# Two-layer decoder trunk with PEER lookup: the first token block's root, reciprocal and output are moved into the second block's picks, and the last pick is dealt with in halves

## The chip, the core and the metric

One NeuronCore of a Trainium2 chip runs the whole program. The time is the device time of one execution in microseconds, taken several times; its median is the number that is forecast. Engines are named as the profile names them: PE (TensorE), PEld (its weight loads), DVE (VectorE), ACT (ScalarE), POOL (GpSimd) and SP (SyncE, which here only issues transfers).

## The reference, cut to what matters

256 tokens of 1024 features go through two layers and a final norm:

```
for l in range(2):
    x = x + gate1 * (merged_attention @ w_out[l])          # token mixers, not touched here
    h2 = rms_norm(x, norm2_g[l]) * (1 + scale2) + shift2
    x = x + gate2 * peer_ffn(h2, ...)                       # 8 heads x 16 rows of u and v for each token
return rms_norm(x, final_g)

rms_norm(x, g) = x * rsqrt(mean(x * x over features) + 1e-6) * g
```

`peer_ffn` takes 128 rows of `u` and 128 rows of `v` for each token, which are picked by that token's own scores: `act = gelu(u_row . h2)`, and the output is the sum of `gate * act * v_row`.

## The kernel before, in words

Features lie on the 128 partitions: `x` holds 8 feature chunks (k) of 256 tokens, chunk k at columns k*256. The 256 tokens are two blocks (t = 0 and 1) of 128. A layer is a stretch of weight products and attention and then a stretch of **picks**: 256 slots n, the first 128 for token block 0, the others for block 1. For each slot POOL gathers 128 rows of 8 KB (a `u` row and its `v` row for each token of the block, 1 MB in all) into a ring of 14 row buffers, `gather`, L1304 to L1316. A gather waits until PE is done with the slot that had the buffer (`slot_done`, L1313). DVE multiplies and sums each row's `u` half with h2 (`pick_dots`, L1113), ACT takes the gelu of a group of dots (`pick_gelu`), DVE multiplies by the gates (`pick_weights`), ACT makes a diagonal matrix for each slot (`pick_diag`), and PE adds diag x `v` row into the accumulator `yac` (`add_pick`, L657), in two halves w of 512 features, one PSUM bank each: `yac[:, 2*t + w, :]`. Groups are of 4 slots, and the last 16 slots of a layer go in groups of 2 and then 1. Each engine's program is in a fixed order; between engines there are only semaphores.

Token block 0 is finished early, amid the picks of block 1: ACT copies its sum out of PSUM at group 34 (L905), PE turns it to features on partitions after slot 144 (`turn`, L517), DVE adds it to `x` at group 38 (`add_half`, L1107, L1261), ACT squares it at group 40 (L909) and PE sums the squares over features into `yac[:, 1, 0:128]` after slot 168 (`ssq_half`, L505).

Token block 1 is finished behind the last slot (**the tail**). ACT loads the table of the square root (L918), ACT and DVE both wait for the last `slot_done` and copy one half each (L920, L1275), both count up `ytok_taken`, and PE's turn waits for both counts (L523). Then come 8 transposes, 8 adds by DVE in two parts (L1278), two squares by ACT (L923), 16 matmul passes of `ssq_half(L, 1)`, a root by ACT over all 256 tokens (`root`, L741), a reciprocal by DVE over all 256 (`inverse`, L935), and 8 products of `x`, gain and reciprocal by DVE over 256 tokens each (`normalised`, L940). After layer 0 this is the start of layer 1's first norm: ACT adds the shift (L752), and PE's `first_two` (L537) follows. After layer 1 it is the final norm, and SP stores all 1 MB with one transfer behind the last of the 8 products (L488 to L490).

Of the kernel before, what the change touches and what calls it, by code (L numbers as in the profile page):

```python
# [40 lines left out]
P = 128  # L41
# [116 lines left out]
assert B_MG + 14 * CH <= B_CACT and B_ADA0 + 2 * CH <= B_Y and B_CACT + D <= B_ADA and 2 * CH == ROW  # L158

B_YT0 = B_QP  # L160
B_YT1 = 0
B_SQT = B_QP

NEG = -1e30
# [34 lines left out]
def build(nc, depth, consts, stream, ada, ada_pairs, subkeys, params, xT, cB, pos, final_g, pairs, outT):  # L199
    with ExitStack() as ctx:  # L200
# [43 lines left out]
        mod_ready = sem("mod_ready")  # L244
        sq_done = sem("sq_done")
        ssq_done = sem("ssq_done")
        rms_done = sem("rms_done")
        xn_done = sem("xn_done")
        src_hi = sem("src_hi")
# [26 lines left out]
        y0T_done = sem("y0T_done")  # L276
        x0_taken = sem("x0_taken")
        sq0_done = sem("sq0_done")
        ytok_taken = sem("ytok_taken")
        yT_done = sem("yT_done")  # L280
        x1_taken = sem("x1_taken")
        sq1_done = sem("sq1_done")
# [152 lines left out]
        @block.sync  # L435
        def _(sp):
            sp.dma_start(cosT[:, :].bitcast(I32), pos).then_inc(con_in, 16)
            sp.dma_start(con[:, :], consts).then_inc(con_in, 16)
            sp.dma_start(cact, cB).then_inc(c_in, 16)

            def load(n, L, i, per):

                src = stream[nth(L, SPLITS, n, i, per), :, :]
                sp.dma_start(raw[:, n % RAW, :], src).then_inc(landed[n % RAW], 16)

            def load_next(L, n, i=0, per=4):

                sp.wait_ge(split_done, nth(L, SPLITS, n - RAW + 1, i, per))
                load(n, L, i, per)

            def load_first(k):

                for a in (k, KD + k):
                    sp.dma_start(ada_first(a), ada[a, :, :]).then_inc(first_ada_in[k], 16)

            load_first(0)
            load_first(1)
            sp.dma_start(x[:, :], xT).then_inc(x_in, 16)
            sp.dma_start(par[:, :], params[0, :, :]).then_inc(params_in, 16)
            load_first(2)  # L460
            load_first(3)
            load(0, 0, 0, 0)
            load_first(4)
            load_first(5)
            load(1, 0, 0, 0)
            load_first(6)
            load_first(7)
            load(2, 0, 0, 0)
            load(3, 0, 0, 0)
            sp.dma_start(fg[:, :], final_g).then_inc(gain_in, 16)  # L470
            sp.dma_start(col(B_SUB, 2 * CH), subkeys[0, :, :]).then_inc(subkeys_in, 16)
            for L in range(depth):
                for n in range(RAW, SPLITS):
                    load_next(L, n)
                    if L and n == M_QB:
                        sp.dma_start(col(B_SUB, 2 * CH), subkeys[L, :, :]).then_inc(subkeys_in, 16)
                if L + 1 < depth:
                    load_next(L, SPLITS)
                    load_next(L, SPLITS + 1)

                    sp.wait_ge(topk_done, (L + 1) * UNITS)
                    sp.dma_start(par[:, :], params[L + 1, :, :]).then_inc(params_in, 16)

                    rows_landed(sp, L, SLOTS - 1)
                    load_next(L, SPLITS + 2)
                    load_next(L, SPLITS + 3)

            sp.wait_ge(xn_done, (2 * depth + 1) * KD)  # L488
            sp.dma_start(outT, col(B_H, KD * T)).then_inc(out_stored, 16)
            sp.wait_ge(out_stored, 16)  # L490


        @block.tensor
        def _(pe):
# [10 lines left out]
            def ssq_half(L, t):  # L505

                for k in range(KD):
                    if t == 0 and k == 0:
                        pe.wait_ge(sq0_done, L + 1)
                    elif t == 1 and k % 4 == 0:  # L510
                        pe.wait_ge(sq1_done, 2 * L + k // 4 + 1)
                    mm = pe.matmul(yac[:, 1, t * P:(t + 1) * P], ones, col(B_SQT + k * P, P),
                                   start=(k == 0), stop=(k == KD - 1))
                if t == 1:
                    mm.then_inc(ssq_done, 1)

            def turn(L, t, source):  # L517

                for k in range(KD):
                    if t == 0 and k == 0:  # L520
                        pe.wait_ge(y0tok_taken, L + 1)
                    elif t == 1 and k % 4 == 0:
                        pe.wait_ge(ytok_taken, 2 * L + 2)  # L523
                    mm = pe.transpose(pg[:, k // 4, k % 4 * P:(k % 4 + 1) * P], col(source + k * P, P), ident)
                    if t == 1 and k % 4 == 3:
                        mm.then_inc(yT_done, 1)
                if t == 0:
                    mm.then_inc(y0T_done, 1)
# [128 lines left out]
            def add_pick(L, n):  # L657

                t = n // (SLOTS // TT)
                pe.wait_ge(diag_done, nth(L, SLOTS, n + 1))  # L660
                for w in range(2):
                    mm = pe.matmul(yac[:, 2 * t + w, :], diag(n), row(n)[:, D + w * 512:D + (w + 1) * 512],  # L662
                                   start=(n % (SLOTS // TT) == 0), stop=(n % (SLOTS // TT) == SLOTS // TT - 1))
                mm.then_inc(slot_done, 1)

            pe.wait_ge(con_in, 32)
# [64 lines left out]
        def _(act):  # L731
# [9 lines left out]
            def root(norm):  # L741

                if norm % 2 == 0 or norm == 1:
                    act.preload_act_table(ACT.Sqrt)
                act.wait_ge(ssq_done, norm)
                nc_act.activation(rms, yac[:, 1, 0:T], ACT.Sqrt, bias=eps, scale=1.0 / D).then_inc(rms_done, 1)

            def modulated(L, w):

# [76 lines left out]
            for L in range(depth):  # L826
# [72 lines left out]
                for g in range(GROUPS):  # L899
                    pick_gelu(L, g)  # L900
                    pick_diag(L, g)
                    if g == EARLY // GROUP - 2:

                        act.wait_ge(slot_done, nth(L, SLOTS, SLOTS // TT))
                        nc_act.activation(col(B_YT0, D), yac[:, 0:2, :], ACT.Copy).then_inc(y0tok_taken, 1)  # L905
                    if g == EARLY // GROUP + 4:

                        act.wait_ge(x0_taken, L + 1)
                        nc_act.activation(col(B_SQT, KD * P).rearrange("p (k t) -> p k t", t=P),  # L909
                                          token_half(x[:, :], 0), ACT.Square).then_inc(sq0_done, 1)  # L910
                    if L + 1 < depth and GROUP_OF[g][1] == SLOTS - 6:

                        act.wait_ge(slot_done, nth(L, SLOTS, SLOTS - 8))
                        act_high(act, L + 1, 0)
                        act_high(act, L + 1, 1)
                    if g % 4 == 0 and g // 4 + 1 < UNITS:
                        pick_exp(L, g // 4 + 1)
                act.preload_act_table(ACT.Sqrt)  # L918
                act.wait_ge(slot_done, nth(L, SLOTS, SLOTS))
                nc_act.activation(col(B_YT1, D // 2), yac[:, 2, :], ACT.Copy).then_inc(ytok_taken, 1)  # L920
                for w in range(2):
                    act.wait_ge(x1_taken, 2 * L + w + 1)
                    nc_act.activation(col(B_SQT + w * 4 * P, 4 * P).rearrange("p (k t) -> p k t", t=P),  # L923
# [6 lines left out]
        def _(dve):  # L930
# [4 lines left out]
            def inverse(norm):  # L935

                dve.wait_ge(rms_done, norm)
                d.link(v.reciprocal(rms, rms))

            def normalised(norm, gain, low=None):  # L940

# [225 lines left out]
            for L in range(depth):  # L1167
# [84 lines left out]
                for u in range(UNITS):  # L1252
                    unit_gates(L, u)
                    for q, g in enumerate(g for g in range(GROUPS) if GROUP_OF[g][0] // PICKS == u):
                        pick_dots(L, g)
                        if u + LOOK < UNITS:
                            if q == 0 and u + LOOK < 8:
                                scores_in(L, u + LOOK)
                            topk_part(L, u + LOOK, q)
                        pick_weights(L, g)  # L1260
                        if g == EARLY // GROUP + 2:  # L1261
                            dve.wait_ge(y0T_done, L + 1)
                            for k in range(KD):
                                ins = add_half(0, k)
                            ins.then_inc(x0_taken, 1)
                        if L + 1 < depth:
                            if GROUP_OF[g] == SHORT[0]:
                                next_mods(L + 1)
                            if GROUP_OF[g][1] == SLOTS - 4:
                                dve_low(dve, L + 1, 0)  # L1270
                                dve_low(dve, L + 1, 1)
                    d.clear()

                dve.wait_ge(slot_done, nth(L, SLOTS, SLOTS))
                v.tensor_copy(col(B_YT1 + D // 2, D // 2), yac[:, 3, :]).then_inc(ytok_taken, 1)  # L1275
                for w in range(2):
                    dve.wait_ge(yT_done, nth(L, 2, w + 1))
                    for k in range(4 * w, 4 * w + 4):  # L1278
                        ins = add_half(1, k)
                    ins.then_inc(x1_taken, 1)  # L1280
                d.clear()
            dve.wait_ge(gain_in, 16)
            normalised(2 * depth + 1, fg)


        @block.gpsimd
# [108 lines left out]
```

## Time and profile before

| | us |
|---|---|
| median of 3 runs | 1830.06 |
| lowest and highest of the 3 | 1828.57, 1831.49 |
| the profiled execution's own time | 1828.28 |
| span of the profile, first to last instruction | 1826.5 |
| mean granted TensorE clock | 0.938 |
| PE, DVE, ACT, POOL busy | 1497.6, 1348.8, 577.4, 508.5 |
| layer 0's picks end, layer 1's picks end | 919.0, 1809.5 |

The span is 1.78 us shorter than the profiled execution's time, and that one is 1.78 us under the median. Times of single steps below come from the profile, in us from the span's start.

### The profile page before, as it was taken

How to read it: one execution, taken by the hardware profiler on the slowest of the kernel's cores; microseconds unless marked ns; L12 is line 12 of the kernel's file. 1: busy time of each engine (PE TensorE's matmuls, PEld its weight loads, DVE VectorE, ACT ScalarE, POOL GpSimd, SP SyncE). 2: the span in 40 equal slices, each digit the busy share in tenths (PEclk: the TensorE clock that was granted, in tenths of full speed). 3: DMA queues.
4: the chain of work that ended last, by engine and by line, in shares of the span. 5: the costliest groups of instructions: out<-in, count | busy, mean ns of one | idle time of the engine just before them, and what ended most of it. 6: DMA issues, size and time to landing. Idle time of an engine off the chain costs nothing.

```text
span 1826.5 us, 18012 instructions
## 1 busy us (share of the span) xinstructions
PE 1497.6 (82%) x6060; PEld 894.8 (49%) x6060; DVE 1348.8 (74%) x3178; ACT 577.4 (32%) x1282; POOL 508.5 (28%) x556
## 2 busy tenths in 40 slices
PE   3999999877778787877889999997877878787886
PEld 2888986333333233333378988932333333333333
DVE  7887999767676777665568886887777676777554
ACT  3465453222121223222245654432121222221222
POOL 0000023433333333333200000253433333333340
PEclk8999999998899999899999999999999998899998
DMA  9877869999999999999957754899999999999994
GB/s 376 282 248 248 282 260 395 422 421 421 421 421 422 421 421 422 421 421 421 405 204 266 248 198 136 336 400 421 422 421 421 421 421 421 421 421 422 421 422 175
DMA packets 102909, 665.35 MB, mean 364 GB/s; under 512 B 11809, under 2 KB 11937, under 8 KB 31649
## 3 DMA queue, kind: packets, MB, share of 16 engines
q0 software_dynamic: 79488, 578.85, 77.3%
q1 hardware_dynamic: 23328, 85.35, 13.4%
q8 instruction: 48, 0.79, 0.2%
q14 instruction: 45, 0.36, 0.0%
HBM read 663.11 MB, written 1.05 MB: 364 GB/s over the span
## 4 chain that ended last, share of the span: by engine, by line
DMA 48%; PE 30%; DVE 16%; ACT 4%; issue 2%; SPq 0%; DVEq 0%; ACTq 0%
DMA big<-pairs,big 30%; DMA late<-pairs,big 17%; PE yac L662 12%; PE acc L428 10%; PE pg L428 3%; DVE big L1121 2%; DVE big L974 2%; DVE wsp L407 2%; PE acc L547 1%; DVE late L1121 1%; ACT big L819 1%; DMA big<-ada 1%; ACT wsp L399 1%; DVE big L1040 1%; ACT big L773 1%
## 5 line engine op out<-in xcount | busy, mean ns | idle before, releaser
L662 PE MATMUL yac<-big 128*128 128x512 f32 x1184 | 564.9, 631 | 129.8 <-ACT big L819 129.8
L662 PE MATMUL yac<-late,big 128*128 128x512 f32 x864 | 430.8, 653 | 121.3 <-ACT big L819 121.3
L662 PEld LDWEIGHTS yac<-big 128*128 128x128 f32 x1184 | 232.3, 201 | 455.3 <-issue 269.7
L1314 POOL DMA_INDIRECT big<-pairs,big x296 | 283.9, 959 | 504.9 <-PE yac L662 390.2
L662 PEld LDWEIGHTS yac<-late,big 128*128 128x128 f32 x864 | 175.2, 208 | 373.7 <-issue 206.3
L1314 POOL DMA_INDIRECT late<-pairs,big x216 | 203.0, 940 | 381.6 <-PE yac L662 328.0
L428 PE MATMUL acc<-hs,wsp 128*128 128x256 f32 x2208 | 285.1, 288 | 6.0 <-ACT big L763 6.0
L428 PEld LDWEIGHTS acc<-hs,wsp 128*128 128x128 f32 x2208 | 272.6, 194 | 11.6 <-ACT big L763 8.6
L1121 DVE CUSTOM_DVE_ANT_0 big<-big,acc 128x1024 f32<-128x1024 f32 x148 | 179.0, 1220 | 111.4 <-DMA big<-pairs,big 111.1
L810 ACT ACTIVATE big<-big 128x4 f32<-128x4 f32 (+1 forms) x138 | 28.3, 205 | 709.9 <-DVE big L1121 709.9
L819 ACT ACTIVATE big<-con,big 128x128 f32<-128x128 f32 x512 | 164.7, 390 | 247.9 <-DVE big L1136 247.4
L1121 DVE CUSTOM_DVE_ANT_0 big<-big,pg 128x1024 f32<-128x1024 f32 x148 | 177.4, 1219 | 82.4 <-DMA big<-pairs,big 82.0
L1121 DVE CUSTOM_DVE_ANT_0 late<-late,acc 128x1024 f32<-128x1024 f32 x108 | 130.9, 1220 | 89.8 <-DMA late<-pairs,big 89.6
L407 DVE TENSOR_TENSOR wsp<-raw,wsp 128x1024 fp32r<-128x1024 f32 (+1 forms) x136 | 161.9, 1194 | 34.2 <-ACT wsp L399 33.9
L1121 DVE CUSTOM_DVE_ANT_0 late<-late,pg 128x1024 f32<-128x1024 f32 x108 | 129.9, 1219 | 61.1 <-DMA late<-pairs,big 60.9
L399 ACT ACTIVATE wsp<-raw 128x1024 fp32r<-128x1024 f32 (+1 forms) x136 | 139.6, 1031 | 71.9 <-PE pg L428 32.3
L1295 POOL DMA_DIRECT2D big<-ada_pairs x40 | 21.4, 537 | 385.9 <-DVE big L974 353.7
L974 DVE CUSTOM_DVE_ANT_0 big<-big 128x1024 f32<-128x1024 f32 x96 | 116.3, 1219 | 13.5 <-DMA big<-ada_pairs 9.4
L428 PE MATMUL pg<-hs,wsp 128*128 128x256 f32 x768 | 94.0, 284 | 8.7 <-DVE hs L968 6.1
L428 PEld LDWEIGHTS pg<-hs,wsp 128*128 128x128 f32 x768 | 92.6, 192 | 10.1 <-issue 10.1
L763 ACT ACTIVATE big<-acc 128x256 f32<-128x256 f32 x100 | 37.4, 374 | 82.7 <-PE acc L428 72.9
L547 PE MATMUL acc<-hs,wsp 128*128 128x256 f32 x128 | 22.1, 348 | 27.6 <-ACT hs L752 27.6
(135 smaller groups left out, 1067.8 us busy)
## 6 DMA issues: line engine op xcount, KB each, us to landing
raw<-stream SPq DMA_DIRECT2D x136, 512.0 KB, 4.5
big<-ada_pairs POOLq DMA_DIRECT2D x40, 1024.0 KB, 7.5
big<-ada SPq DMA_DIRECT2D x16, 512.0 KB, 13.3
big<-pairs,big POOLq DMA_INDIRECT x296, 21.4
late<-pairs,big POOLq DMA_INDIRECT x216, 21.6
big<-subkeys SPq DMA_DIRECT2D x2, 1024.0 KB, 11.8
x<-xT SPq DMA_DIRECT2D x1, 1024.0 KB, 10.1
outT<-big SPq DMA_DIRECT2D x1, 1024.0 KB, 3.9
```

The source lines that it names most:

```text
L399: nc.scalar.activation(split(m, 0, 0, n), raw[:, m % RAW, 0:n], ACT.Copy).then_inc(hi_done, 1)
L407: nc.vector.tensor_tensor(split(m, 1, 0, n), raw[:, m % RAW, 0:n], split(m, 0, 0, n).bitcast(F32), ALU.subtract).then_inc(split_done, 1)
L428: mm = pe.matmul(out, split(m, a, k * P, (k + 1) * P), hs[:, b, k * T:(k + 1) * T], start=(k == k0 and n == 0), stop=(k == k1 - 1 and n == 2))
L547: pe.matmul(outs[c], split(m + c, a, k * P, (k + 1) * P), hs[:, 0, k * T:(k + 1) * T], start=(k == 0 and n == 0), stop=False)
L662: mm = pe.matmul(yac[:, 2 * t + w, :], diag(n), row(n)[:, D + w * 512:D + (w + 1) * 512], start=(n % (SLOTS // TT) == 0), stop=(n % (SLOTS ...
L763: nc_act.activation(dst, acc[:, e % 2, 0:T], ACT.Copy).then_inc(acc_free, 1)
L810: nc_act.activation(col(Q_ACT + n, end - n), col(Q_DOT + n, end - n), ACT.Gelu).then_inc(gelu_done, 1)
L819: nc_act.activation(diag(n), ident, ACT.Copy, scale=col(Q_ACT + n)).then_inc(diag_done, 1)
L974: return v.tensor_tensor_reduce(w, w, cact, 1.0, 0.0, ALU.mult, ALU.add, out)
L1121: ins = v.tensor_tensor_reduce(row(n)[:, 0:D], row(n)[:, 0:D], h2, 1.0, 0.0, ALU.mult, ALU.add, col(Q_DOT + n))
L1295: pool.dma_start(adab(a % SA, AP * CH), ada_pairs[n // AP, :, :]).then_inc(ada_in[a // AP % AB], 16)
L1314: g.indirect_dma_start(row(n), None, pairs, bass.IndirectOffsetOnAxis(ap=col(Q_IDX + n).bitcast(U32), axis=0)).then_inc(row_in[n % RING], 16)
```

## The change

Five things are changed.

1. At group 44 of each layer's picks ACT loads the root's table and takes the root of token block 0's half of `rms`. At group 46 DVE takes its reciprocal. The tail's root and reciprocal are then over the 128 tokens of block 1 only.
2. In the last layer DVE makes token block 0's output at group 46 too (`final_half(0, ...)`, 8 products of 128 tokens), and SP stores these 512 KB at once. The tail makes and stores block 1 only.
3. The store in the tail is cut in two of 256 KB: the first goes when 4 of the 8 products are done.
4. PE signals when the first half (w = 0) of the last slot is added. ACT's copy waits for that signal, not for the last `slot_done`. PE's turn waits for the two copies separately, 4 transposes for each.
5. The buffer of block 1's sum moves from column 0 to the place of the sub-key scores (`B_SKV`), and the output of block 0 lies behind it. The output tensor's layout is (2, 128, 1024), and the host puts it back in order.

```
-B_YT1 = 0
+B_YT1 = B_SKV
+B_OUT0 = B_SKV + D
...
-            sp.wait_ge(xn_done, (2 * depth + 1) * KD)
-            sp.dma_start(outT, col(B_H, KD * T)).then_inc(out_stored, 16)
-            sp.wait_ge(out_stored, 16)
+            sp.wait_ge(out0_done, 1)
+            sp.dma_start(outT[0, :, :], col(B_OUT0, KD * P)).then_inc(out_stored, 16)
+            for w in range(2):
+                sp.wait_ge(xn_done, 2 * depth * KD + 4 * w + 4)
+                sp.dma_start(outT[1, :, w * 4 * P:(w + 1) * 4 * P], col(B_H + w * 4 * P, 4 * P)).then_inc(
+                    out_stored, 16)
+            sp.wait_ge(out_stored, 48)
...
-                if t == 1:
-                    mm.then_inc(ssq_done, 1)
+                mm.then_inc(ssq_done if t == 1 else ssq0_done, 1)
...
-                        pe.wait_ge(ytok_taken, 2 * L + 2)
+                        pe.wait_ge(ytok_taken[k // 4], L + 1)
...
+                    if n == SLOTS - 1 and w == 0:
+                        mm.then_inc(half_done, 1)
...
-                nc_act.activation(rms, yac[:, 1, 0:T], ACT.Sqrt, bias=eps, scale=1.0 / D).then_inc(rms_done, 1)
+                t0 = 0 if norm % 2 == 0 or norm == 1 else P
+                nc_act.activation(rms[:, t0:T], yac[:, 1, t0:T], ACT.Sqrt, bias=eps,
+                                  scale=1.0 / D).then_inc(rms_done, 1)
...
+                    if g == EARLY // GROUP + 8:
+
+                        act.preload_act_table(ACT.Sqrt)
+                        act.wait_ge(ssq0_done, L + 1)
+                        nc_act.activation(rms[:, 0:P], yac[:, 1, 0:P], ACT.Sqrt, bias=eps,
+                                          scale=1.0 / D).then_inc(rms0_done, 1)
...
-                act.wait_ge(slot_done, nth(L, SLOTS, SLOTS))
-                nc_act.activation(col(B_YT1, D // 2), yac[:, 2, :], ACT.Copy).then_inc(ytok_taken, 1)
+                act.wait_ge(half_done, L + 1)
+                nc_act.activation(col(B_YT1, D // 2), yac[:, 2, :], ACT.Copy).then_inc(ytok_taken[0], 1)
...
-                d.link(v.reciprocal(rms, rms))
+                r = rms if norm % 2 == 0 or norm == 1 else rms[:, P:T]
+                d.link(v.reciprocal(r, r))
+
+            def final_half(t, dst, signal):
+
+                for k in range(KD):
+                    ins = v.scalar_tensor_tensor(col(dst + k * P, P), x[:, k * T + t * P:k * T + (t + 1) * P],
+                                                 fg[:, k:k + 1], rms[:, t * P:(t + 1) * P], ALU.mult, ALU.mult)
+                    if t == 1 or k == KD - 1:
+                        ins.then_inc(signal, 1)
...
+                        if g == EARLY // GROUP + 10:
+                            dve.wait_ge(rms0_done, L + 1)
+                            d.link(v.reciprocal(rms[:, 0:P], rms[:, 0:P]))
+                            if L + 1 == depth:
+                                dve.wait_ge(gain_in, 16)
+                                final_half(0, B_OUT0, out0_done)
...
-                v.tensor_copy(col(B_YT1 + D // 2, D // 2), yac[:, 3, :]).then_inc(ytok_taken, 1)
+                v.tensor_copy(col(B_YT1 + D // 2, D // 2), yac[:, 3, :]).then_inc(ytok_taken[1], 1)
...
-            dve.wait_ge(gain_in, 16)
-            normalised(2 * depth + 1, fg)
+            inverse(2 * depth + 1)
+            final_half(1, B_H, xn_done)
```

## Rows read from the trace of the kernel before

**Rows 1.** The page, part 4: shares of the chain that ended last, by line.

```profile
DMA big<-pairs,big 30%; DMA late<-pairs,big 17%; PE yac L662 12%; PE acc L428 10%; PE pg L428 3%; DVE big L1121 2%; DVE big L974 2%; DVE wsp L407 2%; PE acc L547 1%; DVE late L1121 1%; ACT big L819 1%; DMA big<-ada 1%; ACT wsp L399 1%; DVE big L1040 1%; ACT big L773 1%
```

**Rows 2.** Windows: length, busy time (instructions) by engine, clock, DMA share, GB/s.

```profile
1640.00:1700.00 60.00, 49.34 (x103) 20.50 (x102) 41.91 (x112) 13.87 (x38) 23.13 (x25) 0.92 1.01 421
1790.00:1810.00 20.00, 15.75 (x35) 6.02 (x33) 9.85 (x20) 5.62 (x15) 0.00 (x0) 1.00 0.37 154
```

**Rows 3.** Timeline of layer 1's tail: start, duration, instruction, [idle before, releaser].

```profile
1807.27 1.28 ACT L918 ACT_TABLE_LOAD   x1
...
1808.50 0.19 PEld L662 LDWEIGHTS yac<-big 128*128 128x128 f32 x1 [0.24 <-issue]
1809.56 0.60 ACT L920 ACTIVATE big<-yac 128x512 f32<-128x512 f32 x1 [1.00 <-PE yac L662]
1809.56 0.69 DVE L1275 COPY big<-yac 128x512 f32<-128x512 f32 x1 [2.74 <-PE yac L662]
...
1810.31 1.09 PE L524 MATMUL pg<-con,big 128*128 128x128 f32 x8 [0.79 <-DVE big L1275]
1811.00 2.16 DVE L1110 SCALAR_TENSOR_TENSOR x<-pg,big,x 128x128 f32<-128x128 f32 x8 [0.75 <-PE pg L524]
...
1812.85 3.68 PE L512 MATMUL yac<-big,con 128*128 128x128 f32 x16 [1.44 <-ACT big L923]
...
1816.57 0.47 ACT L746 ACTIVATE big<-yac,con 128x256 f32<-128x256 f32 x1 [2.74 <-PE yac L512]
1817.14 1.75 DVE L938 RECIPROCAL big<-big 128x256 f32<-128x256 f32 x1 [3.98 <-ACT big L746]
1818.93 3.26 DVE L948 SCALAR_TENSOR_TENSOR big<-x,fg,big 128x256 f32<-128x256 f32 x8
1822.21 0.35 SPq L489 DMA_DIRECT2D outT<-big  x1
```

**Rows 4.** Timeline behind layer 0's tail, where layer 1 begins.

```profile
928.77 3.30 ACT L752 ACTIVATE hs<-big 128x256 fp32r<-128x256 f32 x8 [2.40 <-DVE big L948]
...
929.42 5.34 PE L547 MATMUL acc<-hs,wsp 128*128 128x256 f32 x32 [3.56 <-ACT hs L752]
```

**Rows 5.** Line L905 by itself: durations in ns, min/median/max.

```profile
L905 ACT ACTIVATE big<-yac x2: 1001/1002/1004, 628.6 to 1518.5; 128x1024 f32<-128x1024 f32 x2
```

**Rows 6.** Line L1128 by itself: durations in ns, min/median/max.

```profile
L1128 DVE RECIPROCAL big<-big x32: 149/155/201, 290.3 to 1767.1; 128x1 f32<-128x1 f32 x32
```

**Rows 7.** Transfer issues: KB each, us from issue to landing.

```profile
outT<-big SPq DMA_DIRECT2D x1, 1024.0 KB, 3.9
...
cosT<-pos SPq DMA_DIRECT2D x1, 128.0 KB, 2.1
```

**Rows 8.** Windows, as in Rows 2: the span's last 9.5 us.

```profile
1817.00:1826.50 9.50, 0.00 (x0) 0.00 (x0) 5.01 (x9) 0.04 (x1) 0.00 (x0) 0.64 0.27 110
```

**Rows 9.** Timeline of ACT in layer 1: end of group 44, start of group 45.

```profile
1620.54 1.28 ACT L805 ACT_TABLE_LOAD   x1
1625.68 0.20 ACT L810 ACTIVATE big<-big 128x4 f32<-128x4 f32 x1 [3.86 <-DVE big L1121]
```

**Rows 10.** Timeline of DVE in layer 1: dots of group 47.

```profile
1638.42 1.21 DVE L1121 CUSTOM_DVE_ANT_0 big<-big,acc 128x1024 f32<-128x1024 f32 x1
...
1641.83 1.22 DVE L1121 CUSTOM_DVE_ANT_0 late<-late,acc 128x1024 f32<-128x1024 f32 x1 [1.04 <-DMA late<-pairs,big]
...
1645.28 1.22 DVE L1121 CUSTOM_DVE_ANT_0 late<-late,acc 128x1024 f32<-128x1024 f32 x1 [2.22 <-DMA late<-pairs,big]
```

**Rows 11.** Line L1314, the gathers by themselves: us from issue to landing.

```profile
DMA to landing us min/median/max: 5.7/21.5/26.1
```

**Rows 12.** Windows as in Rows 2, in layer 1's tail.

```profile
1811.50:1812.00 0.50, 0.00 (x0) 0.00 (x0) 0.50 (x3) 0.00 (x0) 0.00 (x0) 1.00 0.00 0
...
1813.00:1813.50 0.50, 0.50 (x3) 0.50 (x4) 0.16 (x1) 0.30 (x1) 0.00 (x0) 0.50 0.00 0
```

**Rows 13.** Timeline of PE: the 16 passes for token block 0, amid the picks.

```profile
1601.03 1.95 PE L512 MATMUL yac<-big,con 128*128 128x128 f32 x16
```

More of the change, by code:

```diff
@@ L246, in build @@
         ssq_done = sem("ssq_done")
+        ssq0_done = sem("ssq0_done")
+        rms0_done = sem("rms0_done")
+        out0_done = sem("out0_done")
+        half_done = sem("half_done")
         rms_done = sem("rms_done")
@@ L278, in build @@
         sq0_done = sem("sq0_done")
-        ytok_taken = sem("ytok_taken")
+        ytok_taken = [sem(f"ytok_taken{w}") for w in range(2)]
         yT_done = sem("yT_done")
@@ L1390 @@
            for k, v in arrays.items()]
-    out = nc.dram_tensor("outT", (P, KD * T), F32, kind="ExternalOutput").ap()
+    out = nc.dram_tensor("outT", (TT, P, KD * P), F32, kind="ExternalOutput").ap()
     build(nc, depth, *aps, out)
     got = run(nc, [arrays], core_ids=[0]).results[0]["outT"]
-    return got.reshape(P, KD, T).transpose(2, 1, 0).reshape(1, T, D)
+    return got.reshape(TT, P, KD, P).transpose(0, 3, 2, 1).reshape(1, T, D)
```

## The prediction

> **What bounds the kernel now.** I read the chain that ended last first, then the windows of the pick stage, then the timeline of the two tails. In the chain the reader is to see that 47% of the time is DMA, all of it the gathers (30% and 17%), and 12% PE's adding of picks [rows 1]. The windows say why: from 1640 to 1700 us the DMA share is 1.01 at 421 GB/s, so the queues are full, and one row of 1 MB takes 1.049 MB / 421 GB/s = 2.49 us [rows 2]. Nothing that engines do amid the picks counts as long as the queues stay full, but every byte added there does. Behind the last pick it is the other way round: all engines wait for each other in one line, with no cover. In layer 1's tail [rows 3] the last slot's sum is there at 1809.56, when both copies start; then turn, adds, squares, 16 passes, root, reciprocal, 8 products, and the store's issue at 1822.21. That is 12.65 us, and 3.9 us to landing [rows 7]. Layer 0's tail is the same up to the reciprocal and is followed by work that waits in the same way: ACT waited 2.40 us for DVE's first product, PE 3.56 us for ACT [rows 4]. So a microsecond saved there is saved whole.
>
> **The change part by part.** All terms are against the profiled execution.
>
> *The halves of the last slot, in both layers.* ACT's half is ready when w = 0 is added. PE's last four weight loads are 0.43 apart (the last at 1808.50, which ends the series behind 0.19 busy and 0.24 idle) [rows 3], and w = 1 has two of the passes, so w = 0 is done about 0.86 ahead of 1809.56, at 1808.70. The table load ended at 1807.27 + 1.28 = 1808.55, so it just doesn't stand in the way. ACT's copy (0.60) then ends at 1809.30, and PE goes from the last slot straight to the first 4 transposes. But DVE's own copy runs 1809.56 to 1810.25, and DVE can't add before. So its adds start at about 1810.28 in place of 1811.00: **0.70 us**. The second 4 transposes start when that copy ends, at 1810.31 as before, and took 0.69 to the first adds; they are done at 1811.00, before DVE is through its first 4 adds (4 x 0.27 behind 1810.28 = 1811.36). Bounds: 0.5 if the turn's start lags, 0.86 at most. What is late next is DVE's copy.
>
> *Root over 128 columns.* ACT took 0.60 for 512 columns [rows 3] and 1.00 for 1024 [rows 5]: 0.79 ns a column, so 128 fewer save **0.10 us** of the 0.47.
>
> *Reciprocal over 128 columns.* It took 1.75 for 256 [rows 3] and 0.155 for one [rows 6]: 6.3 ns a column, 128 fewer save **0.80 us**.
>
> These three give 1.60 us in each layer.
>
> *The 8 final products over 128 tokens, layer 1.* 8 of 256 columns took 3.26 us. The 8 adds are the same operation over 128 columns and took 2.16 [rows 3]. Saved: **1.10 us**. The adds read PSUM and these read SBUF; the bounds are 0.9 and 1.3.
>
> *The store.* Before: 1 MB, 3.9 us to landing [rows 7]. The last 9.5 us moved 110 GB/s x 9.5 us = 1.05 MB at a share of 0.27, so the engines were busy for 0.27 x 9.5 = 2.57 us of the 3.9, and 1.33 are fixed [rows 8]. Now the first 256 KB are issued 4 products (1.06 us) ahead, need 0.64 us of transfer and are out of the way; the second 256 KB take 1.33 + 0.64 = 1.97 us. From the other side, 128 KB alone took 2.1 us and 1 MB 3.9 [rows 7], which puts 256 KB at 2.36. I take 2.2, between them: **1.7 us** saved, bounds 1.2 and 1.9. Rows of 2 KB in place of 8 KB are the reason for the bound of 1.2. The Trainium skill ("DMA: Bandwidth & Descriptors", section "Bandwidth") says to make transfers of at least 1 MB to get 75% of the peak, which speaks against cutting the store; no run here has a store that was cut. Its rule is on bytes a second, and here it is the time to the last landing that counts, so it changes no term above.
>
> *ACT at group 44, both layers.* Added: one table load of 1.28 and a root of 0.37, before the exponential that stands there already. Its wait for `ssq0_done` is over: the diagonal of slot 179 waits for slot 171, which comes behind the 16 passes on PE. Queued behind on ACT is the gelu of group 45. ACT was idle for 3.86 us before it [rows 9], so 1.65 fit. Cost **0**. Without that cover it would be 1.65 on the picks, which the full queues would still take.
>
> *DVE at group 46.* Added: a reciprocal of 0.95 in both layers, and in layer 1 8 products of 2.16, together about 3.2 us, between the weights of group 46 and the dots of group 47. `rms0_done` came 20 us earlier. Behind it are 4 dots; DVE idled 1.04 and 2.22 us among these, waiting for rows [rows 10]. Started 3.2 us later and run one behind the other, 4 dots of 1.15 end at 1641.6 + 4.6 = 1646.2, and before they ended at 1646.5. So the group's gelu, diagonals and slot releases come when they came: cost **0** in both layers. If it did spill over, gathers are 21.5 us from issue to landing and can do it in 5.7 [rows 11], so some 15 us of queue stand behind it.
>
> *The store of block 0 amid the picks, layer 1.* These 512 KB were moved at the end and are now moved in a stage whose DMA share is 1.01 [rows 2]. 0.524 MB / 421 GB/s = **1.25 us lost**, since each row behind it lands so much later. The bounds: 0, if a store goes beside the loads (no row shows a store against loads), and 2.5, if two streams hinder each other as much again. I take 1.25, as the last MB out moved at 1.05 / 2.57 = 408 GB/s, about the gathers' rate [rows 2, 8]. The rule that speaks against this part is in the same page of the Trainium skill, section "Issuing engines are not separate DMA queues": what SP issues runs on the same 16 engines as POOL's gathers and interleaves with them. By it the term is 1.25, without it 0.
>
> *Buffers, the host's order, one more signal of PE, SP's queue.* 0: in layer 1 SP has nothing else to issue when it waits for block 0's output.
>
> **Sum.** 1.60 (layer 0) + 1.60 + 1.10 + 1.7 (layer 1) - 1.25 = **4.75 us**. Against the profiled execution, 1828.28 - 4.75 = 1823.5. The median is 1.78 above it, and the three runs lie 2.9 us apart, so most of that is scatter between executions; against the median it is 1830.06 - 4.75 = **1825.3 us**.
>
> **The rivals.**
>
> *A: the clock in the tail.* From 1811.50 the granted clock was 1.00 with PE idle, and it fell to 0.50 (1.2 GHz) as the 16 passes ran [rows 12], which took 3.68 us [rows 3]. The same 16 passes amid the picks took 1.95 at full clock [rows 13]. Before it fell PE had stood idle for 0.79 us, worked for 1.09 and idled again for 1.44. With the change the first gap is nearly gone and the second stays, so the fall may not come: 1.73 us more in a layer, up to 3.5 in both, 1821.8 to 1823.6. Layer 0's tail had the fall too. Against it: the median may hold executions without the fall already, so this gain needn't show against the median. The Trainium skill ("TensorE: Matmul & The Clock Gate", "HAM oscillation") has idle gaps as what brings the clock down, which agrees with the row. By that rule alone the passes would take 1.95.
>
> *B: part of the gain isn't there.* The first store's cost at the upper bound (2.5), the second at 2.7, and the turn at 0.5: 4.75 - 1.25 - 0.5 - 0.4 = 2.6 us, so 1827.5. If layer 0's 1.6 are caught by a transfer in layer 1's start it is the same size: 3.15, 1826.9. Against that: the waits behind layer 0's tail are for engines [rows 4].
>
> *C: slower.* The extra 3.2 us of DVE and the store together make group 47's dots late, the release of its 4 buffers and so POOL's gathers late, and the queues run dry. It decides from the point at which the hold-up passes the 15 us of queue; each further microsecond is one of time. To get above 1833.7 it takes 15 + 4.75 + 3.7, some 23 us. Only a wait that I read wrongly could do that, such as `rms0_done` far later than slot 171.
>
> *D: nothing of it reaches the end.* Then 1830; the tail's rows leave no room for it.
>
> **How the numbers follow.** The forecast has 0.5, A 0.22, B 0.23, C 0.03, D 0.02. 0.2% of the median is 3.66 us, about what a measurement of this kernel can tell from no change: faster means under 1826.4. The forecast is 1.1 us inside; with a scatter of medians of about 1 us it falls outside in a fifth. Faster: 0.5 x 0.8 + 0.22 + 0.23 x 0.25 = 0.68. Slower 0.03, same 0.29. The range goes from A (1821.8 less a little of the scatter, as both falls would have to go) to B's 1827.5 and the scatter: 1821.9 to 1828.3.
>
> **What would show it.** In the profile after: reciprocals and roots of 128 columns in the tail (0.95 and 0.37); the adds begin 0.7 us behind the copies' start, not 1.44; the 8 products in about 2.16; last store to landing 2.0 to 2.4; the distance from the last slot's end to the store's issue 12.65 less 2.7; DMA share still 1.01 at group 47; and the stretch from group 46 to the last slot longer by 1.25. If that stretch is unchanged, the store's term is wrong; if the passes take 1.95, A holds; if layer 1's picks start less than 1.6 us earlier, layer 0's gain was caught.

## The result and the profile after

The changed kernel took 1822.12 us in the median of 6 runs (1821.10 to 1824.84) against 1829.55 for the kernel before: ratio 0.9958, 95% interval 0.9947 to 0.9968. That is 7.4 us gained where 4.75 were forecast. A later set of 6 runs on another chip gave 1824.11 against 1829.92 (0.9968, interval 0.9956 to 0.9980), 5.8 us. The profiled execution took 1823.57 us, 4.7 less than the profiled one of before. That this equals the forecast is chance: DVE's copy behind layer 0's last slot started at 921.14 us, 2.1 later than the 919.03 of before. That start scatters (919.58 and 921.25 in two more profiles of the changed kernel), and layer 0's slot 0 dots were 2.0 us late already (292.77 against 290.77), ahead of anything that the change touches. Between these dots and the copy lie all of layer 0's picks, and they took 628.37 us against 628.26. From the copy on the changed kernel gained 7.15 us.

The timeline of layer 1's tail in the changed kernel, to be held against [rows 3]:

```profile
1808.48 1.28 ACT L936 ACT_TABLE_LOAD   x1
1809.91 0.60 ACT L938 ACTIVATE big<-yac 128x512 f32<-128x512 f32 x1
1810.57 0.65 PE L532 MATMUL pg<-con,big 128*128 128x128 f32 x4
1810.77 0.69 DVE L1308 COPY big<-yac 128x512 f32<-128x512 f32 x1 [2.74 <-PE yac L670]
1811.38 2.15 DVE L1137 SCALAR_TENSOR_TENSOR x<-pg,big,x 128x128 f32<-128x128 f32 x8
1811.52 0.66 PE L532 MATMUL pg<-con,big 128*128 128x128 f32 x4 [0.30 <-DVE big L1308]
1812.53 0.63 ACT L941 ACTIVATE big<-x 128x512 f32<-128x512 f32 x1 [2.02 <-DVE x L1137]
1813.21 2.19 PE L521 MATMUL yac<-big,con 128*128 128x128 f32 x16 [1.04 <-ACT big L941]
...
1815.44 0.37 ACT L757 ACTIVATE big<-yac,con 128x128 f32<-128x128 f32 x1 [1.25 <-PE yac L521]
1815.84 0.95 DVE L957 RECIPROCAL big<-big 128x128 f32<-128x128 f32 x1 [2.31 <-ACT big L757]
1816.83 2.19 DVE L962 SCALAR_TENSOR_TENSOR big<-x,fg,big 128x128 f32<-128x128 f32 x8
1817.99 1.38 SPq L497 DMA_DIRECT2D outT<-big  x2
```

The adds begin 0.61 us behind the start of DVE's copy; before it was 1.44. Root, reciprocal and products take 0.37, 0.95 and 2.19. One line has changed that the edit doesn't touch: the 16 passes take 2.19 us, before 3.68. Windows of the changed kernel (columns as in [rows 2]) show why, against [rows 12]:

```profile
1812.00:1813.00 1.00, 0.17 (x2) 0.00 (x0) 1.00 (x5) 0.47 (x1) 0.00 (x0) 1.00 0.00 0
1813.00:1815.50 2.50, 2.19 (x16) 1.94 (x16) 0.53 (x3) 0.85 (x3) 0.00 (x0) 1.00 0.00 0
```

The granted clock stays at 1.00 (2.4 GHz) through the passes, where before it fell to 0.50 (1.2 GHz). Layer 0's tail shows the same, 3.54 and then 2.19 us.

The transfer issues of the changed kernel, for [rows 7]: KB each, us to landing.

```profile
outT<-big SPq DMA_DIRECT2D x1, 512.0 KB, 8.6
outT<-big SPq DMA_DIRECT2D x2, 256.0 KB, 2.0
```

To see where the time went I cut the profiles at four starts in the timeline of DVE that all of them have: the copy behind layer 0's last slot, and the dots of slots 128, 185 and 255 in layer 1. Each number is the distance to the next of these, the last one to the span's end, in us. "Again" is a second profile of the same kernel; the other columns are experiments that are told below.

| stretch | before | again | halves alone | without halves | before, filled | changed | again | late store |
|---|---|---|---|---|---|---|---|---|
| copy to slot 128 | 569.43 | 569.45 | 568.75 | 569.13 | 568.75 | 567.34 | 567.21 | 566.20 |
| slot 128 to 185 | 140.93 | 140.96 | 140.97 | 140.98 | 141.02 | 140.95 | 140.91 | 140.99 |
| slot 185 to 255 | 175.77 | 175.72 | 175.83 | 177.04 | 175.75 | 176.94 | 176.89 | 175.77 |
| slot 255 to the end | 21.32 | 21.28 | 19.02 | 15.98 | 19.83 | 15.07 | 15.07 | 15.07 |

Between before and changed: 2.09 - 0.02 - 1.17 + 6.25 = 7.15 us. The ends of the third stretch, in the timeline of DVE, before

```profile
1629.39 1.22 DVE L1121 CUSTOM_DVE_ANT_0 big<-big,acc 128x1024 f32<-128x1024 f32 x1 [0.82 <-DMA big<-pairs,big]
...
1805.16 1.22 DVE L1121 CUSTOM_DVE_ANT_0 big<-big,acc 128x1024 f32<-128x1024 f32 x1 [0.80 <-DMA big<-pairs,big]
```

and changed:

```profile
1629.43 1.22 DVE L1148 CUSTOM_DVE_ANT_0 big<-big,acc 128x1024 f32<-128x1024 f32 x1 [0.84 <-DMA big<-pairs,big]
...
1806.37 1.22 DVE L1148 CUSTOM_DVE_ANT_0 big<-big,acc 128x1024 f32<-128x1024 f32 x1 [0.80 <-DMA big<-pairs,big]
```

### The profile page after: what moved, and what is told of

Read it like the earlier page. It is cut to its first block, busy times and chain, and to the rows that moved or that the text cites. A ratio compares the mean times of both kernels' runs of the same rounds, so it can differ in the third digit from the quotient of the medians.

```text
span 1821.4 us, 18029 instructions
## 1 busy us (share of the span) xinstructions
PE 1490.5 (82%) x6060; PEld 892.3 (49%) x6060; DVE 1350.4 (74%) x3188; ACT 580.4 (32%) x1286; POOL 507.2 (28%) x556
## 4 chain that ended last, share of the span: by engine, by line
DMA 46%; PE 31%; DVE 17%; ACT 3%; issue 2%; SPq 0%; DVEq 0%; ACTq 0%
DMA big<-pairs,big 29%; DMA late<-pairs,big 16%; PE yac L670 12%; PE acc L433 10%; PE pg L433 4%; DVE big L1148 3%; DVE wsp L412 2%; DVE late L1148 2%; DVE big L1001 2%; PE acc L555 1%; ACT big L831 1%; DMA big<-ada 1%; ACT wsp L404 1%; DVE big L1067 1%; DVE big L1070 1%
## 5 line engine op out<-in xcount | busy, mean ns | idle before, releaser
L670 PE MATMUL yac<-big 128*128 128x512 f32 x1184 | 571.7, 638 | 142.9 <-ACT big L831 142.9
L670 PE MATMUL yac<-late,big 128*128 128x512 f32 x864 | 418.4, 638 | 116.0 <-ACT big L831 116.0
L670 PEld LDWEIGHTS yac<-late,big 128*128 128x128 f32 x864 | 171.0, 203 | 359.5 <-issue 198.2
```

## The experiments

### The halves alone

```
 kernel before, and:
+B_YT1 = B_SKV
+                        pe.wait_ge(ytok_taken[k // 4], L + 1)
+                    if n == SLOTS - 1 and w == 0:
+                        mm.then_inc(half_done, 1)
+                act.wait_ge(half_done, L + 1)
```

> The kernel before with the halves of the last slot alone (part 4 and the moved buffer): ACT waits for the first half, and PE's turn waits for the two copies one by one. Theory 1 (the clock falls in the tail because PE stands idle between the last slot, the turn and the 16 passes, and the halves close the first gap): the adds start 0.6 us behind DVE's copy in place of 1.44 in both layers, the 16 passes take about 2.2 us in place of 3.54 and 3.68, so each tail is 2.2 us shorter, some 3 to 4.5 us in all (ratio 0.9975 to 0.9984). Theory 2 (the fall is chance, part of the scatter between executions): the passes' time is mixed and only 2 x 0.83 = 1.7 us are gained (0.9991).

1826.73 us against 1829.79, ratio 0.9984 (0.9975 to 0.9993): 3.1 us. The 16 passes took 2.19 in both tails:

```profile
1812.71 2.19 PE L513 MATMUL yac<-big,con 128*128 128x128 f32 x16 [1.04 <-ACT big L926]
```

Layer 1's tail is 2.30 us shorter, 0.83 from the adds and 1.49 from the clock. The passes also follow the turn more closely, by 1.04 us in place of 1.44, so the halves shorten both gaps of PE. Layer 0's tail is 2.19 shorter (0.83 and 1.35), but only 0.68 of it is left at slot 128. The first place where it goes is layer 1's first product, whose 32 passes took 5.34 us before:

```profile
928.52 6.42 PE L548 MATMUL acc<-hs,wsp 128*128 128x256 f32 x32 [3.56 <-ACT hs L755]
```

```profile
926.50:927.00 0.50, 0.00 (x0) 0.00 (x0) 0.50 (x1) 0.00 (x0) 0.00 (x0) 1.00 0.00 0
927.00:927.50 0.50, 0.00 (x0) 0.00 (x0) 0.47 (x2) 0.00 (x0) 0.00 (x0) 0.56 0.00 0
...
927.00:934.00 7.00, 5.48 (x26) 5.51 (x27) 6.96 (x18) 5.20 (x10) 0.00 (x0) 0.51 0.00 0
```

The second fence has windows ahead of these passes and over them: the clock fell from 1.00 to half at 927, in the 3.56 us for which PE waited, and is at half through nearly all passes. In the kernel before it fell ahead of this product too, but was back at full before the product's end:

```profile
929.00:932.00 3.00, 2.58 (x12) 2.61 (x13) 3.00 (x9) 3.00 (x9) 0.00 (x0) 0.50 0.00 0
932.50:933.00 0.50, 0.50 (x6) 0.50 (x6) 0.50 (x3) 0.50 (x2) 0.00 (x0) 1.00 0.00 0
```

### The change without the halves

```
 changed kernel, and:
-                        pe.wait_ge(ytok_taken[k // 4], L + 1)
+                        pe.wait_ge(ytok_taken[0], L + 1)
+                        pe.wait_ge(ytok_taken[1], L + 1)
-                act.wait_ge(half_done, L + 1)
+                act.wait_ge(slot_done, nth(L, SLOTS, SLOTS))
```

> The changed kernel without the halves: the turn waits for both copies, which wait for the last slot; root, reciprocal, output and stores stay as changed. The tail's reciprocal, root, products and stores save 0.90 in layer 0 and 0.90 + 1.1 + 1.9 in layer 1, less 1.2 for the store amid the picks. Theory 1 (the clock falls for PE's gaps, which stand here as before): the 16 passes take 3.5 to 3.7 us again, 3.0 to 3.6 us gained in all (ratio 0.9980 to 0.9984). Theory 2 (the fall is chance): the passes take 2.2 us about as often as in the changed kernel, and the time is within 1.7 us of the changed kernel's (0.9968 and up).

1826.24 us, ratio 0.9980 (0.9971 to 0.9989): 3.6 us, the upper end of theory 1. But the profile has one tail of each kind. The timeline of PE in layer 0 and in layer 1:

```profile
922.63 3.48 PE L521 MATMUL yac<-big,con 128*128 128x128 f32 x16 [1.45 <-ACT big L940]
```

```profile
1811.67 1.06 PE L533 MATMUL pg<-con,big 128*128 128x128 f32 x8 [0.88 <-DVE big L1307]
1814.17 2.19 PE L521 MATMUL yac<-big,con 128*128 128x128 f32 x16 [1.44 <-ACT big L940]
```

Layer 0's tail had gaps of the same size (0.87 and 1.45 us) and the fall; in layer 1's, with 0.88 and 1.44 us, the clock stayed up. So the gaps make the fall possible, and don't force it.

### The kernel before, PE's gaps filled

```
+            def fill(times):
+                for _ in range(times):
+                    pe.transpose(acc[:, 0, 0:P], ident, ident)
+                fill(4)
                 turn(L, 1, B_YT1)
+                fill(8)
                 ssq_half(L, 1)
```

> The kernel before with 4 transposes of the identity on PE ahead of the last turn and 8 between turn and the 16 passes, in both layers, into a PSUM bank that nobody reads then: they fill some 0.5 of the 0.79 us and 1.1 of the 1.44 us in which PE was idle. Nothing else is changed. Theory 1 (idle PE brings the clock down): the granted clock stays at full through the 16 passes, which take about 2 us in place of 3.5 to 3.7, and the kernel gains 2.5 to 3 us (ratio 0.9984 to 0.9986). Theory 2 (chance): the time is that of the kernel before or a little over, since the fillers delay turn and passes by up to 0.3 us each.

1827.60 us, ratio 0.9989 (0.9980 to 0.9998): 2.2 us gained by transposes whose result nobody reads.

```profile
1809.90 0.60 PE L533 MATMUL acc<-con 128*128 128x128 f32 x4
1810.85 1.09 PE L524 MATMUL pg<-con,big 128*128 128x128 f32 x8 [0.35 <-DVE big L1282]
1811.78 1.04 PE L533 MATMUL acc<-con 128*128 128x128 f32 x8
1813.39 2.19 PE L512 MATMUL yac<-big,con 128*128 128x128 f32 x16 [0.57 <-ACT big L930]
```

The work of the tail is that of [rows 3], and the 16 passes take 2.19 us again. So PE's idle time is what lets the clock fall. Which of the two gaps counts isn't shown: the fillers shorten both (0.35 and 0.57 us), and so do the halves. Up to slot 128 0.68 us were gained, and 1.49 in layer 1's tail. In layer 0 0.43 of the tail's 1.35 went in layer 1's first product, where the clock was at half for longer than before (5.77 us for the 32 passes in place of 5.34), so the expected 2.5 to 3 us were not reached.

### The store of block 0 behind the last row

```
 changed kernel, and:
             sp.wait_ge(out0_done, 1)
+            rows_landed(sp, depth - 1, SLOTS - 1)
             sp.dma_start(outT[0, :, :], ...)
```

> The changed kernel, but SP issues the store of token block 0 only when the last gathered row has landed, so that it meets no gather. Theory 1 (the store costs the gathers its own transfer time, 1.25 us): the stretch from group 46's dots to the last dot is 1.2 us shorter than in the changed kernel, and the whole is 1.0 to 1.25 us faster than it (ratio to before about 0.9951). Rival: the stretch was longer for another reason (DVE's extra 3.2 us) and stays so; no gain.

1821.04 us, ratio 0.9955 (0.9942 to 0.9969). By the medians it can't be told from the changed kernel. The profile can: the stretch from slot 185 to 255 is 175.77 us, as in the kernel before, and DVE's extra work is still in it. So the 1.17 us were the store's.

```profile
1802.95 0.35 SPq L495 DMA_DIRECT2D outT<-big  x1
...
1814.53 1.38 SPq L498 DMA_DIRECT2D outT<-big  x2
```

The late store goes out at 1802.95, lands 2.6 us later and is long done when the tail's own stores come, so it costs nothing at the end either (15.07 us from slot 255 on, as in the changed kernel).

### The store of block 0 three times

```
+            for n in range(3):
+                sp.dma_start(outT[0, :, :], ...).then_inc(out_stored, 16)
+                sp.wait_ge(out_stored, 16 * n + 16)
```

> The changed kernel, but SP stores token block 0's 512 KB three times amid the picks, to the same place, each behind the landing of the one before. Theory 1 (a store amid the gathers costs them its own transfer time): 2 x 1.25 = 2.5 us slower than the changed kernel, and the stretch from slot 185's dot to the last dot is 2.5 us longer (176.94 + 2.5 = 179.4). Rival (it was DVE's extra work that made the stretch 1.2 us longer): no difference to the changed kernel.

1826.01 us, ratio 0.9982 (0.9973 to 0.9991). The stretch is 1807.54 - 1628.15 = 179.39 us:

```profile
1628.15 1.22 DVE L1150 CUSTOM_DVE_ANT_0 big<-big,acc 128x1024 f32<-128x1024 f32 x1 [0.83 <-DMA big<-pairs,big]
...
1807.54 1.22 DVE L1150 CUSTOM_DVE_ANT_0 big<-big,acc 128x1024 f32<-128x1024 f32 x1 [0.80 <-DMA big<-pairs,big]
```

With no, one and three stores it is 175.77, 176.94 and 179.39: 1.17 and twice 1.22 us for each 512 KB. The median lies 3.9 us over the changed kernel's, more than these 2.45; the intervals leave room for either, and the surplus isn't explained.

### DVE's products of block 0 six times

```
+                                for n in range(6):
+                                    final_half(0, B_OUT0, out0_done)
+                                    dve.wait_ge(out0_done, n + 1)
```

> The changed kernel, but DVE makes token block 0's output six times at group 46, one behind the other (5 x 2.2 = 11 us more, and the store 11 us later). The idle time of DVE in group 47 (3.26 us) covers none of these. Theory 1 (the gathers' queue of some 15 us hides a hold-up of DVE): within 0.5 us of the changed kernel. Rival (DVE's work amid the picks is on the path once its idle time is used up): up to 11 us slower.

1823.62 us, ratio 0.9968 (0.9956 to 0.9980), 1.5 us over the changed kernel, and in the profile the stretch from slot 185 to 255 is 178.49, 1.55 longer. Neither theory's number: the queue hid most of the 11 us, but not all. The first gather behind the hold-up in the changed kernel and in this one, and this kernel's windows around it:

```profile
1654.62 0.94 POOL L1347 DMA_INDIRECT big<-pairs,big  x1 [7.25 <-PE yac L670]
```

```profile
1665.55 0.94 POOL L1349 DMA_INDIRECT big<-pairs,big  x1 [16.40 <-PE yac L670]
```

```profile
1660.00:1665.00 5.00, 3.50 (x4) 1.51 (x5) 4.83 (x14) 1.28 (x4) 0.00 (x0) 0.50 0.80 334
1665.00:1670.00 5.00, 5.00 (x11) 2.20 (x10) 4.86 (x14) 2.33 (x6) 2.25 (x3) 0.86 0.60 203
```

The gather is 10.93 us late, the DMA share falls to 0.80 and 0.60, and 1.55 us are lost. So about 10.93 - 1.55 = 9.4 us of hold-up are free here, which is an estimate from this one run. The changed kernel's own 3.2 us of DVE used none of it, since group 47's last dot came when it had before.

### One store in the tail

```
-            for w in range(2):
-                sp.wait_ge(xn_done, 2 * depth * KD + 4 * w + 4)
-                sp.dma_start(outT[1, :, w * 4 * P:(w + 1) * 4 * P], ...)
+            sp.wait_ge(xn_done, 2 * depth * KD + 8)
+            sp.dma_start(outT[1, :, :], col(B_H, KD * P)).then_inc(out_stored, 16)
```

> The changed kernel, but token block 1's 512 KB are stored with one transfer behind the last product. By the terms of the prediction (1.33 fixed and 2.57 us for each MB) it lands 2.6 us behind its issue, against 2.0 for the second of two stores: the last product's end to the span's end is 0.6 us longer than in the changed kernel (2.42). Rival (a cut store costs as much as it saves): no difference.

The transfer landed 2.6 us behind its issue, as worked out, against 2.0 for the second of two. From slot 255 to the end it is 15.69 us, 0.62 over the changed kernel. So by this one profile cutting the store is worth 0.6 us. Its one time was 1825.42 us; 1.4 us of what it lies over the changed kernel's profile of 1823.57 are in the stretch up to slot 128 (568.75), as layer 1's first product took 6.76 us at half clock.

### Before and changed once more

> The kernel before once more, for one more profile of its tails. Theory 1 (PE's idle time brings the clock down in the tail): 3.5 to 3.7 us for the 16 passes in both layers again. Theory 2 (it depends also on when the picks end, and so is mixed): 2.2 us in one or both.

> The changed kernel once more, for one more profile of its tails. Theory 1 (PE's idle time sets the clock): about 2.2 us for the 16 passes in both layers again. Theory 2 (mixed): 3.5 in one of them.

1828.67 and 1821.79 us. Passes of before in layer 0 and layer 1:

```profile
922.75 3.58 PE L512 MATMUL yac<-big,con 128*128 128x128 f32 x16 [1.44 <-ACT big L923]
```

```profile
1813.28 3.66 PE L512 MATMUL yac<-big,con 128*128 128x128 f32 x16 [1.44 <-ACT big L923]
```

The changed kernel took 2.19 in both. Over all profiles of this study: of the 6 tails with both gaps 5 had the fall. Of the 22 tails (in 11 profiles) in which the halves or fillers shortened both gaps, none had it. So it isn't mere scatter, and it most likely belongs to the median of the kernel before, of which two executions were profiled.

### A version with the late store and filled gaps

```
 the kernel with the late store, and:
                 turn(L, 1, B_YT1)
+                fill(6)
                 ssq_half(L, 1)
+                if L + 1 < depth:
+                    fill(18)
```

> The kernel with the late store of block 0 (e4_late), and PE filled with transposes of the identity in the tails: 6 ahead of the 16 passes (0.8 of 1.04 us idle) and, behind layer 0's tail, 18 ahead of layer 1's first product (2.4 of 2.66 us idle). Theory (PE's idle time ahead of layer 1's first product brings the clock down there): its 32 passes take 5.1 us in place of 5.3 to 6.4 in the runs where the clock fell, 0.3 to 1 us gained against the changed kernel's start of layer 1, and 0 to 0.5 against e4_late, whose profile had no fall there. Rival: the fillers delay what they stand ahead of by up to 0.2 us each, and nothing is gained.

1819.49 us, ratio 0.9949 (0.9935 to 0.9962). Layer 1's first product began behind an idle time of 0.69 us in place of 2.66, and its passes took 5.12. The kernel with the late store had 5.13 there without fillers, so between these two profiles the fillers changed nothing. But that one was the exception: in the other 11 profiles without these 18 fillers the clock was at half for part of the product or all of it (5.30 to 6.76 us), and in both with them it stayed at 1.00 (5.12 and 5.13 us). Then this kernel and the changed one were run side by side on another chip:

> The changed kernel beside the next one on the same chip. Both theories: about 1822 us, ratio to before 0.9958.

> The kernel with the late store and the filled tails once more, beside the changed kernel. Theory: the late store gives 1.2 us (the stretch from slot 185's dot to the last one is 175.8 us in place of 176.9) and the fillers ahead of layer 1's first product 0.2 to 1.2, so 1.5 to 2.5 us faster than the changed kernel. Rival: what the profiles showed for single stretches is lost in the start of layer 1's gathers, and the two are within 1 us.

1824.11 us (0.9968, 0.9956 to 0.9980) for the changed kernel and 1820.77 (0.9953, 0.9939 to 0.9966) for this one, 3.3 us less. The stretch from slot 185 to 255 was 176.89 and 175.65. The intervals against the kernel before overlap, but on this chip the slowest of the 5 runs of this kernel (1822.30) is under the fastest of the 6 of the changed one (1822.79). It is the fastest seen. What the fillers alone give in time isn't shown.

## Why the prediction was right and wrong

**The terms that were summed came nearly as forecast; the sum left out the clock.** 1822.12 lies 3.2 us under the predicted 1825.3, and 0.2 above the lower end of the range (1821.9). The gain was 7.4 us where 4.75 were forecast. The time that came is that of rival A (1821.8 to 1823.6), which had a chance of 0.22.

**The step that failed is the clock.** The sum took the 16 passes as unchanged and put the fall of the clock into rival A, with the argument that "the median may hold executions without the fall already, so this gain needn't show against the median". All four tails of before that were profiled had the fall, and no tail with the halves or the fillers did. It was worth 1.49 us in layer 1 and 1.35 in layer 0, not 1.73, since PE now waits for ACT's second square ahead of the second 8 passes: they start at 1814.24, and that square ends at 1813.56 + 0.63 = 1814.19. The halves should have been costed with it. Of the 2.40 us that the profiles have over the forecast (7.15 - 4.75), 1.49 are this in layer 1's tail, 0.49 are layer 0's (2.09 for 1.60), and the rest are adds, stores and the store amid the picks, each off by some 0.1. The Trainium skill ("TensorE: Matmul & The Clock Gate", section "HAM oscillation") names idle gaps as what brings the clock down. The trace agrees in kind, but the section's example has waits of 3 to 5 us, and here gaps of 0.79 and 1.44 us were enough in 5 of 6 tails; the measurement decides.

**"A microsecond saved there is saved whole"** held only in part for layer 0. The tail there gave 3.10 us to the reciprocal's end, and 2.09 were left at slot 128. 0.24 had gone by the first matmul of layer 1's third weight product, which came 14.62 us behind the copy's start in place of 17.48: the clock was at half for part of the first product, here for longer than before (5.58 us for 32 passes, 5.34 before). Some 0.63 lie in the first 128 slots of layer 1, from 306.93 to 307.56 us between the dots of slots 0 and 128. Seven profiles have the code of the changed kernel up to slot 128. In them these slots took 306.77 to 307.56 us, so this part is mostly scatter. The whole stretch from the copy to slot 128 took 566.19 to 568.75 in them, 0.7 to 3.2 us less than before. The 0.7 is the one with 6.76 us in the first product; the 3.2 are two, with 5.34 and 5.13. So the tail's gain can arrive whole, the clock in that product decides part of it, and the cause of the rest is open.

**The terms that held.** The adds: 0.83 a layer for 0.70, since they start 0.61 us behind the copy's start, at the end of DVE's copy. Root 0.10, reciprocal 0.80. Products 1.07 for 1.10. Stores in the tail: the last issue to the span's end took 2.42 in place of 4.27, 1.85 for 1.7. The store of block 0 amid the picks cost 1.17 for the 1.25 forecast, and 1.22 for each one added. The rule of the Trainium skill that the prediction named here ("DMA: Bandwidth & Descriptors", section "Issuing engines are not separate DMA queues") holds: SP's store takes the gathers' time by its bytes. The advice of the Trainium skill on large transfers (same page, section "Bandwidth") is on bytes a second; by the time to the last landing, two of 256 KB in the tail ended 0.6 us ahead of one of 512 KB.

**What the store of block 0 was worth.** The sum has 1.7 us gained at the end and 1.25 lost amid the picks. The run with one store splits the measured 1.85: 0.60 come from cutting the tail's store in two, and 1.25 from having 512 KB less to store there. Against the 1.17 lost amid the picks, moving the store forward gained next to nothing. What it made possible, the products of block 0 amid the picks, gained the 1.07.

**The costs of zero held.** ACT's load and root ended well before group 45's gelu, ahead of which ACT was still idle for 2.21 us (3.86 before). DVE's 3.2 us went into the waits of group 47:

```profile
1625.70 0.21 ACT L822 ACTIVATE big<-big 128x4 f32<-128x4 f32 x1 [2.21 <-DVE big L1148]
...
1641.53 1.22 DVE L1148 CUSTOM_DVE_ANT_0 big<-big,acc 128x1024 f32<-128x1024 f32 x1
...
1645.31 1.22 DVE L1148 CUSTOM_DVE_ANT_0 late<-late,acc 128x1024 f32<-128x1024 f32 x1 [0.27 <-DMA late<-pairs,big]
```

The group's last dot starts at 1645.31, 0.03 us later than in [rows 10], in a profile whose slot 185 was 0.04 later.

**Rival C's point was too high.** It said that the queue hides 15 us. With 10.9 us of hold-up it was already partly dry. It would have made no difference here.

Rival B's upper bounds for the two stores weren't met: 1.17 for 2.5 amid the picks, and 2.0 for 2.7 in the tail.

## What to carry to other kernels

In a chain where engines wait for each other, look at PE's idle time ahead of each run of its passes together with the granted clock: a gap that is closed can pay twice, here 0.83 us by itself and 1.4 by the clock, and a few transposes whose result nobody reads can pay as well. Where the DMA queues are full, output stored early costs its bytes at the gathers' rate, here 1.17 us for what it saved at the end, 1.25; a store that waits for the last gathered row saves the same and costs nothing. A hold-up of an engine amid the picks is free as long as its own waits and the queue cover it, and the second cover is smaller than issue-to-landing times suggest.

## What I had not expected of the hardware

The clock's fall moves. In the kernel with the halves alone, the passes of the tail ran at full clock, and layer 1's first product, 3.56 us of idle PE later, ran at half for longer than before (6.42 us against 5.34). The kernel with one store had 6.76 there behind 2.66 us of idle PE. The kernel with the late store had the same 2.66 us and a full clock:

```profile
927.00:934.00 7.00, 6.75 (x47) 6.13 (x48) 7.00 (x16) 5.42 (x12) 0.00 (x0) 1.00 0.00 0
```

So the same product behind the same idle time takes 1.6 us more or less from one execution to the next. Part of what a change in front of such a gap seems to gain or lose is this.
